# A mixture-of-experts kernel: staging six of an expert's twelve weight units and copying them to their places

## What was changed

Six places of 8 KB per partition, free during the expert stage, become a second home ("stage") for units 0 to 5. For every expert after the first SyncE loads units 0 to 5 into the stage, as soon as the stage's earlier contents have been copied out; units 6 to 11 go to their fixed places as before. At the end of each pass ScalarE copies units 0, 2, 4 and VectorE units 1, 3, 5. The source is the stage if the next pass is another expert's (`fresh` is 1), and otherwise the fixed place itself, so that the unit is then copied onto itself. TensorE waits for the copy in place of the load. The new tensor fresh_i holds a flag for every pass.

```diff
-        wring = at("wring", [P, UNITS, KQ, D], F32, 0)
+        halls = at("halls", [P, 181 * KB // 4], F32, 0)
...
+        STAGES = [R0 + i * KB for i in (12, 20, 32, 40, 64, 72)]
+        STAGED = len(STAGES)
+        UNIT = KQ * D
...
+        def copy_unit(engine, copy, u, fresh, loaded, p1):
+
+            home = place_of(u) * UNIT
+            src = engine.snap(fresh * (STAGES[u] // 4 - home) + home)
+            engine.wait_ge(unit_used[u], p1)
+            engine.wait_ge(unit_loaded[u], loaded)
+            copy(halls[:, home:home + UNIT], halls[:, bass.ds(src, UNIT)]).then_inc(unit_copied[u], 1)
...
# SyncE
             sp.wait_ge(tables_ready, 1)
-            with sp.Fori(1, NE) as e:
-
+            sp.wait_ge(acc_set, 16 * (NT + 1))
+            sp.wait_ge(bgu_ready, 1)
+            sp.wait_ge(h2_stored, 16 * NT)
+            for u in range(STAGED):
+                sp.wait_ge(unit_copied[u], 1)
+                sp.dma_start(stage_of(u), expert_unit(1, u)).then_inc(unit_loaded[u], 16)
+            passes_before = sp.value_load(pend_i[0:1, 0:1], min_val=1, max_val=MAX_PASSES)
+            for u in range(STAGED, UNITS):
+                sp.wait_ge(unit_used[u], passes_before)
+                sp.dma_start(home_of(u), expert_unit(1, u)).then_inc(unit_loaded[u], 16)
+            with sp.Fori(2, NE) as e:
+
+                passes_to = sp.value_load(pend_i[0:1, bass.ds(e - 2, 1)], min_val=1, max_val=MAX_PASSES)
+                copies_to = sp.snap(passes_to + 1)
                 passes_before = sp.value_load(pend_i[0:1, bass.ds(e - 1, 1)], min_val=1, max_val=MAX_PASSES)
-                for u in range(UNITS):
+                for u in range(STAGED):
+                    sp.wait_ge(unit_copied[u], copies_to)
+                    sp.dma_start(stage_of(u), expert_unit(e, u)).then_inc(unit_loaded[u], 16)
+                for u in range(STAGED, UNITS):
                     sp.wait_ge(unit_used[u], passes_before)
-                    sp.dma_start(wring[:, place_of(u)], expert_unit(e, u)).then_inc(unit_loaded[u], 16)
+                    sp.dma_start(home_of(u), expert_unit(e, u)).then_inc(unit_loaded[u], 16)
...
# ScalarE, before the passes and at the end of each
+            for u in range(STAGED):
+                sc.wait_ge(unit_loaded[u], 16)
+                sc.sem_inc(unit_copied[u], 1)
...
                 tokens_in(p2)
-
+                e_next = sc.value_load(etab_i[0:1, bass.ds(p1, 1)], min_val=0, max_val=NE - 1)
+                fresh = sc.value_load(fresh_i[0:1, bass.ds(p1, 1)], min_val=0, max_val=1)
+                loaded = sc.snap(e_next * 16 + 16)
+                for u in (0, 2, 4):
+                    copy_unit(sc, a.copy, u, fresh, loaded, p1)
...
# VectorE, at the end of each pass
                 v.scalar_tensor_tensor(y_row[:], bank[2][:], weight_of[:, bass.ds(p, 1)], gate2_row[:], ALU.mult, ALU.mult).then_inc(y_ready, 1)
+                for u in (1, 3, 5):
+                    copy_unit(ve, v.tensor_copy, u, fresh, loaded, p1)
...
# TensorE, gate_up
-                pe.wait_ge(unit_loaded[UPC * b + q], loaded)
+                u = UPC * b + q
+                if u < STAGED:
+                    pe.wait_ge(unit_copied[u], p1)
+                else:
+                    pe.wait_ge(unit_loaded[u], loaded)
```

More of the change, by code:

```diff
@@ L206, in build_program @@
         gate_left = at("gate_left", [P, NT, NE], F32, rest + 5 * KB)
+        fresh_i = at("fresh_i", [P, NP_TAB], I32, R0 + 90 * KB + 640)
         row_of = at("row_of", [P, NP_TAB], I32, R0 + 90 * KB)
@@ L254, in build_program @@
         unit_loaded = [sem(f"unit_loaded{i}") for i in range(UNITS)]
+        unit_copied = [sem(f"unit_copied{i}") for i in range(6)]
         unit_used = [sem(f"unit_used{i}") for i in range(UNITS)]
@@ L266, in build_program @@
         acc_set, parts_step, row_step, rows_known = sem("acc_set"), sem("parts_step"), sem("row_step"), sem("rows_known")
+        copies_over = sem("copies_over")
         acc_got = [sem(f"acc_got{i}") for i in range(NT)]
@@ L353, in build_program, with stage_of, home_of @@
         EXPERT_FREE = [STREAM[G0 - RING0 + i][1:] for i in range(3)] + [None] + [STREAM[G0 - RING0 + i][1:] for i in (3, 4)]
+        STAGES = [R0 + i * KB for i in (12, 20, 32, 40, 64, 72)]
+        STAGED = len(STAGES)
+        UNIT = KQ * D
+        def stage_of(u):
+            return halls[:, STAGES[u] // 4:STAGES[u] // 4 + UNIT].rearrange("p (k n) -> p k n", k=KQ)
+        def home_of(u):
+            home = place_of(u) * UNIT
+            return halls[:, home:home + UNIT].rearrange("p (k n) -> p k n", k=KQ)
         def place_of(u):
@@ L417, in _ @@
                         sp.wait_ge(EXPERT_FREE[u // 2][0], EXPERT_FREE[u // 2][1])
-                sp.dma_start(wring[:, place_of(u)], expert_unit(0, u)).then_inc(unit_loaded[u], 16)
+                sp.dma_start(home_of(u), expert_unit(0, u)).then_inc(unit_loaded[u], 16)
             sp.wait_ge(tables_ready, 1)
-            with sp.Fori(1, NE) as e:
+            sp.wait_ge(acc_set, 16 * (NT + 1))
[11 more added lines that the diff above has]
+                copies_to = sp.snap(passes_to + 1)
                 passes_before = sp.value_load(pend_i[0:1, bass.ds(e - 1, 1)], min_val=1, max_val=MAX_PASSES)
-                for u in range(UNITS):
+                for u in range(STAGED):
+                    sp.wait_ge(unit_copied[u], copies_to)
+                    sp.dma_start(stage_of(u), expert_unit(e, u)).then_inc(unit_loaded[u], 16)
+                for u in range(STAGED, UNITS):
                     sp.wait_ge(unit_used[u], passes_before)
-                    sp.dma_start(wring[:, place_of(u)], expert_unit(e, u)).then_inc(unit_loaded[u], 16)
+                    sp.dma_start(home_of(u), expert_unit(e, u)).then_inc(unit_loaded[u], 16)
             n_passes = sp.value_load(passes_i[0:1, 0:1], min_val=NE, max_val=MAX_PASSES)
@@ L428, in _ @@
             sp.wait_ge(y_stored, stored)
+            sp.wait_ge(copies_over, 1)
             for n in range(NT):
@@ L768, in _ @@
                 tokens_in(p2)
+                e_next = sc.value_load(etab_i[0:1, bass.ds(p1, 1)], min_val=0, max_val=NE - 1)
[3 more added lines that the diff above has]
+                    copy_unit(sc, a.copy, u, fresh, loaded, p1)
+            copies = sc.snap(n_passes + 1)
+            for u in range(STAGED):
+                sc.wait_ge(unit_copied[u], copies)
+            sc.sem_inc(copies_over, 1)
             a.activation(warm[:], ident[:, 0:8], ACT.Sqrt)
@@ L1101, in _ @@
             link(v.tensor_copy(etab_i[:], etab[:]))
+            link(v.tensor_tensor(fresh_i[:, 1:NP_TAB], etab[:, 1:NP_TAB], etab[:, 0:NP_TAB - 1], ALU.is_gt))
             link(v.scalar_tensor_tensor(ybase[:], iota_p[:], float(PT), bank[6][:, NP_TAB:2 * NP_TAB], ALU.mult, ALU.add))
@@ L1134, in _ @@
                 next_pick(p2, p2)
+                e_next = ve.value_load(etab_i[0:1, bass.ds(p1, 1)], min_val=0, max_val=NE - 1)
+                fresh = ve.value_load(fresh_i[0:1, bass.ds(p1, 1)], min_val=0, max_val=1)
+                loaded = ve.snap(e_next * 16 + 16)
                 def gate_and_multiply(b):
@@ L1427, in transpose_tokens, with gate_up @@
                 mm.then_inc(xt_done, 1)
-            def gate_up(b, q, loaded):
-                pe.wait_ge(unit_loaded[UPC * b + q], loaded)
+            def gate_up(b, q, loaded, p1):
+                u = UPC * b + q
[3 more added lines that the diff above has]
+                    pe.wait_ge(unit_loaded[u], loaded)
                 for kk in range(KQ):
@@ L1435, in gate_up @@
                         mm = t.matmul(bank[b][PT * c:PT * c + PT, :], xT[:, k % 4, k // 4, :],
-                                      wring[:, place_of(UPC * b + q), kk, c * CW:(c + 1) * CW], start=False, stop=(k == NK - 1))
+                                      home_of(UPC * b + q)[:, kk, c * CW:(c + 1) * CW], start=False, stop=(k == NK - 1))
                 mm.then_inc(unit_used[UPC * b + q], 1)
@@ L1446, in down @@
                         mm = t.matmul(bank[2][PT * hf:PT * hf + PT, :], aT[:, b, m, c, :],
-                                      wring[:, place_of(2 * UPC + q), kk, hf * CW:(hf + 1) * CW], start=(k == 0), stop=(k == NK - 1))
+                                      home_of(2 * UPC + q)[:, kk, hf * CW:(hf + 1) * CW], start=(k == 0), stop=(k == NK - 1))
                 mm.then_inc(unit_used[2 * UPC + q], 1)
@@ L1500, in _ @@
                     for q in range(UPC):
-                        gate_up(b, q, loaded)
+                        gate_up(b, q, loaded, p1)
                         if b == 1 and q == 1:
```

## The program it belongs to

```python
SEQ, D_MODEL, N_EXPERTS, TOP_K, D_EXPERT = 512, 1024, 32, 4, 1024      # all float32

logits = xt @ router_w + router_b
top_val, top_idx = lax.top_k(logits, TOP_K)
gates = jax.nn.softmax(top_val, axis=-1)
...
def expert_block(args):
    tok, g, e = args
    xb = xt[tok]
    gu = xb @ w_gu[e] + b_gu[e]                     # w_gu: 32 x 1024 x 2048
    x_glu = jnp.minimum(gu[:, 0::2], SWIGLU_LIMIT)
    x_lin = jnp.clip(gu[:, 1::2], -SWIGLU_LIMIT, SWIGLU_LIMIT)
    act = x_glu * jax.nn.sigmoid(SWIGLU_ALPHA * x_glu) * (x_lin + 1)
    y = act @ w_dn[e] + b_dn[e]                     # w_dn: 32 x 1024 x 1024
    return y * g[:, None].astype(y.dtype)
...
x = x + gate2 * moe_ffn(h, ...)
return rmsnorm(x, final_gain)
```

## Baseline

| what | before |
|---|---|
| median of 3 runs | 1737.09 us |
| profiled execution, time / span | 1732.82 / 1731.0 us |
| PE busy (share of span) | 1486.0 us (86%) |
| DVE busy | 514.1 us (30%) |
| ACT busy | 214.1 us (12%) |
| DMA queue q1, share of 16 engines | 66.5% (443.59 MB) |
| idle of the gate/up matmuls, ended by a weight load | 103.3 us |
| idle of the down matmuls, ended by a weight load | 32.8 us |
| mean granted TensorE clock | 0.968 |

### Profiler output for the unedited kernel

How to read it: one execution, slowest core, us unless ns; L and a number is a source line. 1 busy time by engine, 2 the same in 40 slices (tenths; PEclk the granted TensorE clock), 3 DMA queues, 4 the chain that set the end, 5 groups by cost and what they waited for, 6 DMA issues and landing times.

```text
span 1731.0 us, 19690 instructions
## 1 busy us (share of the span) xinstructions
PE 1486.0 (86%) x6866; PEld 588.0 (34%) x6867; DVE 514.1 (30%) x1217; ACT 214.1 (12%) x517; POOL 168.1 (10%) x160
## 2 busy tenths in 40 slices
PE   0899999977989779998779877789988989997894
PEld 0475545544323223332223222223322333332231
DVE  2555747475212112222112211112211222221122
ACT  1212324321000000000000000000000000000002
POOL 1000000040111001110101010011101101110100
PEclk9999998985999999999999999999999999999997
DMA  9515621424889998889998999987698985399813
GB/s 300 186 50 174 240 67 80 140 88 168 335 317 396 399 404 315 295 295 405 399 404 314 402 399 405 404 317 266 235 399 317 404 316 194 107 399 404 329 21 115
DMA packets 155815, 484.86 MB, mean 280 GB/s; under 512 B 25008, under 2 KB 28080, under 8 KB 155536
## 3 DMA queue, kind: packets, MB, share of 16 engines
q1 hardware_dynamic: 134144, 443.59, 66.5%
q0 software_dynamic: 11440, 25.73, 6.2%
q10 hardware_dynamic: 10208, 15.25, 2.7%
HBM read 465.38 MB, written 19.15 MB: 280 GB/s over the span
## 4 chain that ended last, share of the span: by engine, by line
PE 40%; SPq 34%; DMA 8%; DVE 3%; issue 3%; ACT 1%; ACTq 0%; POOLq 0%; DVEq 0%
SPq L425 33%; PE bank L1435 18%; PE bank L1446 9%; DMA wring<-in_expert_w_down_dram 7%; PE bank L1348 3%; PE bank L1238 2%; PE bank L1267 1%; PE bank L1453 1%; PE bank L1324 1%; PE bank L1499 1%; PE bank L1461 1%; PE bank L1387 1%; PE bank L1426 1%; PE bank L1291 1%; DVE ada_acc L868 1%
## 5 line engine op out<-in xcount | busy, mean ns | idle before, releaser
L1435 PE MATMUL bank<-wring,xT 128*64 128x512 f32 x3072 | 708.5, 599 | 103.8 <-DMA wring<-in_expert_w_gate_up_dram 103.3
L1435 PEld LDWEIGHTS bank<-wring,xT 128*64 128x64 f32 x3072 | 209.5, 137 | 532.8 <-issue 322.5
L1446 PE MATMUL bank<-wring,aT 128*64 128x512 f32 x1536 | 358.2, 599 | 32.8 <-DMA wring<-in_expert_w_down_dram 32.8
L1139 DVE TENSOR_SCALAR lin<-bank 128x256 f32<-128x256 f32 x96 | 40.7, 424 | 667.5 <-ACT sig L746 667.5
L528 POOL DMA_INDIRECT acc_rows<-y_row,row_now x48 | 75.9, 1580 | 1132.5 <-DVE y_row L1154 1112.0
L1446 PEld LDWEIGHTS bank<-wring,aT 128*64 128x64 f32 x1536 | 102.4, 136 | 243.2 <-issue 187.8
L746 ACT ACTIVATE sig<-bank 128x256 f32<-128x256 f32 x96 | 36.9, 384 | 747.2 <-PE bank L1435 747.2
L1238 PE MATMUL bank<-hT,ring 128*128 128x512 f32 x208 | 94.5, 611 | 1.2 <-DVE hT L853 1.2
L751 ACT COPY aT<-bank 128x256 f32<-128x256 f32 x96 | 35.7, 372 | 426.8 <-PE bank L1453 426.8
L1348 PE MATMUL bank<-ring,oT 128*128 128x512 f32 x128 | 59.0, 616 | 0.2 <-DVE oT L945 0.2
L1041 DVE TENSOR_SCALAR row_fill<-bank,scatter_base 128x1 f32<-128x1 f32 x50 | 13.8, 277 | 149.0 <-PE bank L1421 149.0
(11 more groups left out here) (247 smaller groups left out, 988.0 us busy)
## 6 DMA issues: line engine op xcount, KB each, us to landing
wring<-in_expert_w_gate_up_dram SPq DMA_DIRECT2D x256, 1024.0 KB, 18.4
wring<-in_expert_w_down_dram SPq DMA_DIRECT2D x128, 1024.0 KB, 18.4
ring<-in_ada_w_dram SPq DMA_DIRECT2D x12, 2048.0 KB, 12.9
ring<-in_w_in_dram SPq DMA_DIRECT2D x2, 2048.0 KB, 8.3
ring<-in_w_out_dram SPq DMA_DIRECT2D x2, 2048.0 KB, 15.3
ring<-in_w_in_dram SPq DMA_DIRECT2D x3, 1024.0 KB, 8.7
x_in<-in_x_dram ACTq DMA_DIRECT2D x1, 2048.0 KB, 17.3
ring<-in_w_in_dram SPq DMA_DIRECT2D x8, 256.0 KB, 5.9
```

The lines of the kernel that those rows point to most:

```text
L1435: mm = t.matmul(bank[b][PT * c:PT * c + PT, :], xT[:, k % 4, k // 4, :], wring[:, place_of(UPC * b + q), kk, c * CW:(c + 1) * CW], start=F ...
L1446: mm = t.matmul(bank[2][PT * hf:PT * hf + PT, :], aT[:, b, m, c, :], wring[:, place_of(2 * UPC + q), kk, hf * CW:(hf + 1) * CW], start=(k ...
```

## A guess before measuring

Expert passes were taken as bound by TensorE (22.6 us) or weight loads (about 33 us per expert). 34 - 2 - 20 = 12 us gained, about 9 us after register work: 1728 us, range 1712 to 1747 us.

## On the chip

Change in run time: -1.3%.

The kernel after takes 1720.31 us (median of 4 runs, 1712.64 to 1725.05), against 1737.54 us of the kernel before beside it (4 runs). The ratio is 0.9869, with a 95% interval of 0.9834 to 0.9904: 1.3% faster, about 17 us. The profiled execution has a span of 1710.8 us against 1731.0, 20.2 us less.

A forecast was written before the change was run, and what follows sets the result against it.

The forecast's parts named there:

- gain in the chains: Expert stage, loads after an expert's last pass: weights complete at 34.5 us instead of 40; 5.7 us in each of six, 34 us.
- loss at the start: First staged load now waits for the stores of acc_rows, costing some 2 us.
- stall in each pass: TensorE waits 1.0 us for unit 1, copied by VectorE after y_row; about 20 passes carry it on, costing 20 us.
- first load of the second half: The six unstaged units wait for their use, from 13 us into an expert's last pass.
- start-up of 5 us: DMA's slow start in an expert's last pass: 5 us before the change, and 5 us again beside 16.5 us of transfer after.
- ScalarE's copies: At a pass's end, from xT done at 1243.6: about 2 us, ready near the next pass's 1246.4, hardly late.
- VectorE's copy: Behind y_row, which ends 1.34 us into the next pass: 2048 elements take about 1.2 us, unit 1 ready near 2.9.
- the way to a slower kernel: VectorE copies one element per cycle, 2.2 us; stalls about 2.1 us, 42 us in all; about 1746 us; slower by over 1%: 0.16.
- register work: Allowance for small register work, lowering the expected gain from 12 us to about 9 us.

## Afterwards

### Why the prediction was right in direction, and where its terms were off

The prediction forecast 1728 us and a small gain, 9 us, as a balance of a gain in the chains (the stretches at the loads' pace that begin with an expert's last pass), a loss at the start and a stall in each pass. Measured were 1720.3 us against 1737.5 us, ratio 0.9869. The time lies in its range of 1712 to 1747 us, but the gain was about twice the forecast, and a gain over 1% was given a chance of only 0.27.

**The main cause.** The kernel gained because six of the next expert's twelve weight units are in SBUF or on their way when an expert's last pass starts, so that its last unit lands sooner: 36.8 us after that start on average, instead of 41.1 us. With the same stage and the same copies, but each staged unit loaded only after its use in the last pass, the kernel took 1754.6 us, 34 us more than with the change and about 14 us more than the kernel before; the last unit landed at 41.0 us again. In the trace the chains of loads that follow such a pass got shorter by 4.4 to 4.7 us in each of the five that can be read alone.

**The gain per chain.** The prediction took 5.7 us for each of six chains, whatever the number of passes, and 34 us in all; it had the weights complete 40 us after the start of a last pass without the stage and 34.5 us with it, and the difference of these is 5.5. The mechanism was right, the size was too large: they were complete at 41.1 and 36.8 us. (It reckoned with 33 us for each of three later experts, where 32.55 us passed; that makes the first of these two figures come out 1 us early.) The five chains gave 22.6 us. The last one fell from 141.0 to 136.3 us, 4.7 us: 27.3 us in all. This is net of one stalled pass in each chain; the prediction's own figure, with its 1.0 us for each of these six passes taken off, is 28 us. That the two agree so well is partly luck: both the gain and the stall to be taken off it were too large. That the number of passes doesn't matter was right: the chains behind experts of 2, 3 and 4 passes gained 4.4 to 4.7 us alike, because the second half of the units can't leave before the last pass has used its places. That first load of the second half was issued 13.6 to 14.0 us into the pass, where the prediction said 13, and the last landed 23 us later, where it said 21.5. The idle time and the slow start of DMA are still there: beyond the 2.71 us that a unit takes at full pace, 6.7 us went by with six units staged, 6.3 without a stage, and 5.3 with three. So the start-up of 5 us that the prediction kept fixed was both larger and not fixed. For that reason three staged units, with which the kernel took 1730.1 us, still took 18.1 us off the five chains, and not half of 22.6.

**The stall of a pass.** The prediction let TensorE wait 1.0 us for unit 1 in each pass at its own pace, because VectorE copies it only behind y_row. The place and the reason were right; the size was 0.68 us (22.6 us became 23.28 us), and about 0.3 us in a pass that follows one at the loads' pace. The prediction had unit 1 ready 2.9 us into the pass, though its own terms, 1.34 us to the end of y_row and 1.2 us of copy, make 2.5; it was ready at 2.5, and TensorE wanted it at 2.1 rather than 1.9. Of the 20 us that the prediction charged for 20 passes, 14 us belong to the 14 passes that a chain's gain doesn't already hold; they cost 9.1 us. With only that copy moved ahead of y_row, two passes took 45.20 us again, as before the change, and the kernel 1709.9 us. ScalarE's copies, which the prediction called hardly late, cost nothing.

**The copy itself.** VectorE's copy was estimated at 1.2 us and took 1.231 us; the way to a slower kernel, one element per cycle and 2.2 us, did not happen (its sum, 34 - 2 - 42, comes to 1747 us, where the prediction wrote 1746). The Trainium skill, "VectorE: DVE Perf Modes", section "What auto-detection actually checks", says that an operation with a single source uses two ports when source and destination both lie in SBUF under a condition on their outer dimension. The traces agree: 2048 elements in 1.231 us are 0.60 ns each, and this includes the fixed part.

**The start.** The prediction had the first staged load wait for the stores of acc_rows and lose 2 us. The wait was there, the loss was not; this step was wrong. What SyncE waited for ahead of its first staged load (us in total, times, longest):

```profile
SPq L448 <- DMA acc_rows<-resid: 34.2, 1, 34.2
```

The last of these stores landed at 435.35 us and the load was issued at 435.41 us. But that is still 3.9 us earlier than the first load of expert 1 before (439.27 us), which had to wait until TensorE had used unit 0 for the first time, and the stretch to expert 2's last pass got 2.4 us shorter. The prediction counted the new wait and left out the old one that it replaces.

**The rest.** The 3 us set aside for register work didn't appear apart from the stall. At the end 1.2 us came on top that the prediction didn't have. In the profiled execution, which gained 20.2 us, the start (2.9 us gained with the experts' start 0.5 us earlier, in place of 2 lost), the stall and the allowance were too gloomy by about 5, 5 and 3 us, the chains too hopeful by under 1 us, and the end was missed by 1.2 us: 20 us gained rather than 9.

### What to carry to other kernels

A load queue that must start anew at every change of weights loses time each time. Staging a part of the next set gains per restart, not per pass, and only the difference between what a staged unit takes to transfer and how much it puts off the first load that must wait (here 2.7 and 1.9 us); work out both, and try a small stage first, since three units gave 18.1 of the 22.6 us that six gave. When a new wait is put ahead of a load, compare it with the old wait that it replaces. A copy put into a pass costs what its place in its engine's order makes the consumer wait, not its length: look for the idle gap just ahead of the operation it now follows. When a wait moves from a load to a copy, read what the copy waited for before blaming the copy.

### What the runs showed of the hardware that was not expected

**GpSimd's descriptor work was held up by VectorE's copies.** The indirect DMA that adds y_row took 1.58 us on GpSimd before; beside three copies it takes 2.69 us and ends where the third copy ends (693.98 + 2.69 = 696.67; the copies run from 693.09 to 696.59). With two copies behind y_row it took 1.77 us, ending at 683.64 where the copies ended at 683.33:

```profile
680.98 2.35 DVE L389 COPY halls<-halls 128x2048 f32 x2
681.87 1.77 POOL L568 DMA_INDIRECT acc_rows<-y_row,row_now  x1 [19.54 <-DVE y_row L1211]
```

Beside a single copy, with three staged units, it took 1.77 us as well, so not every copy adds to it. In a pass this is hidden. After the last pass it is not: from the last y_row to the reading back of acc_rows went 6.4 us before and 7.5 us after. The Trainium skill, "SBUF — State Buffer", section "Who interferes with whom", says that VectorE in a two-port mode and GpSimd share a pair of ports which one instruction holds for its whole length, and that TensorE and ScalarE never wait for it. The traces agree as far as they go: beside three copies GpSimd ended with the last of them, units 0 to 3 went through TensorE in 7.04 us beside copies of both engines, and ScalarE's three copies took 5.50 us whether VectorE copied three units beside them or two.

**The granted clock fell in passes that were bound by DMA anyway.** In such a stretch it was 1.00 before and 0.96 after, and over the whole execution 0.968 and 0.955. First before, then after:

```profile
560.00:600.00 40.00, 30.05 (x136) 8.44 (x132) 6.41 (x18) 2.48 (x6) 4.66 (x4) 1.00 1.03 397
```

```profile
560.00:600.00 40.00, 32.65 (x146) 9.91 (x142) 12.34 (x24) 8.71 (x10) 3.85 (x3) 0.96 1.03 398
...
592.71 0.39 PE L1561 MATMUL bank<-bias_parts,pick_e 128*64 128x512 bf16 x2
595.08 5.35 PE L1497 MATMUL bank<-halls,xT 128*64 128x512 f32 x16 [1.98 <-ACT halls L389]
```

Unit 4, copied by ScalarE in 1.9 us after its load, comes 2.0 us late behind a few spread-out units, and the 16 matmuls after it take 5.35 us instead of 3.65. The granted clock from 595.0 to 600.4 us is 0.68, so part of them ran at 1.2 GHz, and it is 1.00 again from there to 613.0 us. It cost nothing that can be seen. TensorE has caught up by the last down unit (a wait of 0.29 us for its load, at 610.91 us), and with early loads undone a chain with the same dips took 141.1 us against 141.0 us before the change.
